# The opening of a block: modulation columns closed pair by pair, with two chunks of the first norm behind each

## What was changed

The first tile of `ada_w` is asked for ahead of x. The sum of squares is taken from x as it lands (tokens on partitions, features along the row) by ScalarE with an accumulator, and GpSimd multiplies each row by its rstd. TensorE turns these rows a second time, two chunks at a time. The tiles are fetched in the order 0, 4, 1, 5, 2, 6, 3, 7 into four slots; tile p holds the shift of chunks 2p and 2p+1, tile 4+p their scale. After each pair its columns are closed, and its two chunks go through ScalarE (both the float32 value and the rounded high part) and VectorE (low part); the last two chunks' float32 values are made by VectorE. TensorE's work for the modulation and the turned rows stands between the products of the projection's first tile, ahead of chunks 2, 4 and 6. The last of the eight tiles is halved: VectorE takes four row blocks, TensorE four. The first weight tile of the projection is asked for behind the second modulation tile, the second behind the last. The 8 products that kept TensorE busy ahead of the projection (`kept_busy`, 16 recorded) are gone. The transposes to X, with their copies, stay.

```diff
@@ load_parts @@
+        act.wait_ge(x_in, 16)
+        for b in range(NB):
+            act.activation(xr[:, b, :], xt[:, b, :], ACT.Square, accum_out=squares_of[:, b:b + 1])
+        act.preload_act_table_set(EXP_AND_LOG)
+        act.drain()
+        act.wait_ge(params_out, 1)
+        act.activation(logs, squares_of, ACT.Ln, bias=st.eps_col(1e-6), scale=1.0 / D)
+        act.drain()
+        act.activation(rstd, logs, ACT.Exp, scale=-0.5).then_inc(rstd_in, 1)
         for c in range(KC):
             act.wait_ge(xt_turned, c + 1)
             act.activation(st.X[:, c, :], st.PS[:, c % 4, :], ACT.Copy).then_inc(x_out, 1)
...
+        pool.wait_ge(rstd_in, 1)
+        for b in range(NB):
+            pool.tensor_scalar(xr[:, b, :], xt[:, b, :], rstd[:, b:b + 1], 1.0, ALU.mult, ALU.mult).then_inc(scaled, 1)
@@ opening_parts, in place of modulation_parts and first_norm_parts @@
+    ORDER = [n for p in range(PAIRS) for n in (p, PAIRS + p)]
+    BY_PE, BY_BOTH, HALF = (1, 2), 7, KC // 2
...
+    @credits.sync
+    def _(sp):
+        fetch_first(sp, 0)
...
     @part.sync
     def _(sp):
+        fetch_first(sp, 1)
...
+    def turn_rows(pe, c):
+        if c >= 2:
+            pe.wait_ge(hi_in, c - 1)
+            if c - 2 >= DVE_FROM:
+                pe.wait_ge(y_in, c - 1 - DVE_FROM)
+        for b in range(NB):
+            mm = pe.transpose(TURNED(c)[:, b * P:(b + 1) * P], load.rows[:, b, c * P:(c + 1) * P], st.ident)
+        mm.then_inc(turned, 1)
...
     @part.tensor
     def _(pe):
+        pe.wait_ge(load.c_act, 1)
+        add_up(pe, 0)
+        add_up(pe, 4).then_inc(pair_summed, 1)
+        pe.wait_ge(*load.rows_in)
+        turn_rows(pe, 0)
+        turn_rows(pe, 1)
+        pe.wait_ge(copied, 1)
+        whole(pe, 1)
+
+    def among_chunks(pe, k):
+        if k == 2:
+            turn_rows(pe, 2)
+            turn_rows(pe, 3)
+            add_up(pe, 5).then_inc(pair_summed, 1)
+            whole(pe, 2)
+            add_up(pe, 6).then_inc(pair_summed, 1)
+        elif k == 4:
+            turn_rows(pe, 4)
+            turn_rows(pe, 5)
+            add_up(pe, 3)
+            pe.wait_ge(gain_in, PAIRS - 1)
+            products(pe, BY_BOTH, range(HALF, KC))
+        elif k == 6:
+            add_up(pe, BY_BOTH).then_inc(pair_summed, 1)
+            turn_rows(pe, 6)
+            turn_rows(pe, 7)
...
+    @part.vector
     def _(dve):
+        dve.wait_ge(load.c_act, 1)
+        add_tile(dve, 0)
+        add_tile(dve, 4)
+        dve.wait_ge(*load.first_turned)
         dve.tensor_copy(st.params[:, 0:P], st.PS[:, 7, 0:P])
+        dve.drain().then_inc(copied, 1)
+        pair_of_columns(dve, 0)
+        low(dve, 0)
+        low(dve, 1)
+        add_tile(dve, 5)
+        pair_of_columns(dve, 1)
+        add_tile(dve, 6)
+        low(dve, 2)
+        low(dve, 3)
+        pair_of_columns(dve, 2)
+        add_tile(dve, 3)
+        add_tile(dve, 7)
+        low(dve, 4)
+        low(dve, 5)
+        pair_of_columns(dve, 3)
...
+            act.activation(hi[c], TURNED(c), ACT.Identity, bias=shift[:, c:c + 1],
+                           scale=gain[:, c:c + 1]).then_inc(hi_in, 1)
...
@@ first_steps @@
-            dq.beside_load = lambda sp, i, p: mod_products.second_slot_free(sp) if p == 0 else [small_loads(sp), *(load_later(sp, n) for n in beside[1])]
+            dq.beside_load = lambda sp, i, p: [fetch_first(sp, j) for j in range(2, 8)] if p == 0 else \
+                [small_loads(sp), *(load_later(sp, n) for n in beside[1])]
             dq.by_pairs = True
-            dq.kept_busy = 8
+            dq.within = lambda pe, i, p, k: among_chunks(pe, k) if p == 0 else None
```

More of the change, by code:

```diff
@@ L238, in load_parts @@
     (cleared, lam_in, heads_in, rows_in, x_in, turned, params_out, xt_turned, x_out,
-     lam_done, c_in, c_act, squares_in, first_rows_in, others_in) = sems(
+     lam_done, c_in, c_act, squares_in, first_rows_in, others_in, rstd_in, scaled) = sems(
         nc, ctx, "ld", "cleared lam_in heads_in rows_in x_in turned params_out xt_turned x_out lam_done c_in c_act "
-                 "squares_in first_rows_in others_in")
+                 "squares_in first_rows_in others_in rstd scaled")
     rows = st.A[:, 22:24, :].rearrange("p c (s n) -> p (c s) n", s=4)
     xt = st.A[:, 2:10, :].rearrange("p (b c) n -> p b (c n)", b=NB)
+    xr = st.A[:, 10:18, :].rearrange("p (b c) n -> p b (c n)", b=NB)
+    squares_of, logs, rstd = (st.cols[:, n * NB:(n + 1) * NB] for n in range(3))
     lam = st.extra[:, 1, :].rearrange("p (v n) -> p v n", n=64)
@@ L394, in _, with opening_parts @@
         dve.tensor_scalar(st.subln, col(st, "diff_subln_g", 0), 1.0 - LAMBDA_INIT, None, ALU.mult)
-    part.eps_in = params_out, 1
+    part.rows = xr
+    part.rows_in = scaled, NB
     return part, small_loads, beside_weights, columns, lam_part
-def modulation_parts(nc, st, t, c_act, first_turned, norm_sum):
+def opening_parts(nc, st, t, load, hi, lo, scratch):
     ctx = ExitStack()
-    SLOT = lambda s: st.raw_slot(s) if s < 2 else LATER_SLOT(s - 2)
-    LATER_SLOT = lambda s: st.spare[:, 4 * s:4 * s + 4, :].rearrange("p c (h n) -> p (c h) n", h=2)
-    N, BY_PE = 4, (2, 5)
+    N, ROUNDS, PAIRS = 4, 2, 4
+    SLOT = lambda s: st.spare[:, 4 * s:4 * s + 4, :].rearrange("p c (h n) -> p (c h) n", h=2)
+    ORDER = [n for p in range(PAIRS) for n in (p, PAIRS + p)]
+    BY_PE, BY_BOTH, HALF = (1, 2), 7, KC // 2
+    by_dve = [0, 4, 5, 6, 3, 7]
+    assert sorted([*by_dve, *BY_PE]) == sorted(ORDER)
     landed = sems(nc, ctx, "ada", " ".join(f"landed{s}" for s in range(N)))
     free = sems(nc, ctx, "ada", " ".join(f"free{s}" for s in range(N)))
-    asked, added, by_pe, later_added, later_summed = sems(
-        nc, ctx, "ada", "asked added by_pe later_added later_summed")
+    asked, added, pair_summed, gain_in, copied, later_added, later_summed = sems(
+        nc, ctx, "ada", "asked added pair_summed gain copied later_added later_summed")
+    turned, y_in, hi_in, lo_in = sems(nc, ctx, "n1", "turned y hi lo")
     first = 2 * D // TW
     later = 5 * D // TW - first
-    rounds, by_dve = first // N, [n for n in range(first) if n not in BY_PE]
     silu_c = st.small[:, 8:8 + KC]
@@ L420, in modulation_parts, with fetch, fetch_first, load_later @@
     odd_sum = st.extra[:, 0, 0:TW]
+    BANK = lambda n, b: 6 if (n, b) == (BY_BOTH, 1) else 6 + n % PAIRS % 2
+    column = lambda n, b: st.PS[:, BANK(n, b), 2 * n + b:2 * n + b + 1]
+    TURNED = lambda c: st.PS[:, 4 + c % 2, :]
+    y = lambda c: scratch[:, c % 4, :]
+    DVE_FROM = KC - 2
+    gain, shift = st.gain, st.mod
     w = t["ada_w"][0].rearrange("(k p) n -> p k n", p=P)
-    part, credits, rest, later_v = (Part(c) for c in (ctx, *(ExitStack() for _ in range(3))))
+    part, credits, later_v = (Part(c) for c in (ctx, *(ExitStack() for _ in range(2))))
     assert later % N == 0
-    def load(sp, slot, s, turn, c0):
+    def fetch(sp, s, turn, c0):
         sp.wait_ge(free[s], turn + 1)
         sp.sem_inc(asked, 1)
-        sp.dma_start(slot, w[:, :, ds(c0, TW)]).then_inc(landed[s], 16)
+        sp.dma_start(SLOT(s), w[:, :, ds(c0, TW)]).then_inc(landed[s], 16)
+    def fetch_first(sp, j):
+        fetch(sp, j % N, j // N, ORDER[j] * TW)
+    def load_later(sp, n):
+        fetch(sp, n % N, n // N + ROUNDS, (first + n) * TW)
+    def wait_landed(e, n):
+        j = ORDER.index(n)
+        e.wait_ge(landed[j % N], 16 * (j // N) + 16)
+        return j % N
+    @credits.sync
+    def _(sp):
+        fetch_first(sp, 0)
     @part.sync
     def _(sp):
[L432 to L443, removed]
+        fetch_first(sp, 1)
     @credits.gpsimd
@@ L448, in _, with add_up @@
             pool.nop().then_inc(free[s], 1)
+    def turn_rows(pe, c):
[6 more added lines that the diff above has]
+        mm.then_inc(turned, 1)
+    def add_up(pe, n):
+        pe.wait_ge(added, by_dve.index(n) + 1)
+        for b in range(2):
+            for odd in range(2):
+                mm = pe.matmul(column(n, b), sums[:, 2 * by_dve.index(n) + odd, b * P:(b + 1) * P], st.ones[:, 0:1],
+                               start=(odd == 0 and n != BY_BOTH), stop=(odd == 1))
+                if n == BY_BOTH and b == 0 and odd == 0:
+                    mm.then_inc(free[ORDER.index(n) % N], 1)
+        return mm
@@ L450, in _, with products, whole @@
+    def products(pe, n, ks):
+        s = wait_landed(pe, n)
+        for b in range(2):
+            for k in ks:
+                mm = pe.matmul(column(n, b), SLOT(s)[:, k, b * P:(b + 1) * P], silu_c[:, k:k + 1],
+                               start=(k == ks[0]), stop=(k == KC - 1 and len(ks) == KC))
+        return mm, free[s]
+    def whole(pe, n):
+        mm, freed = products(pe, n, range(KC))
+        mm.then_inc(freed, 1)
     @part.tensor
     def _(pe):
-        column = lambda n, b: st.PS[:, 6, 2 * n + b:2 * n + b + 1]
@@ L485, in accumulate @@
+    def accumulate(dve, tile, even, odd, ks=range(KC)):
+        for k in ks:
             a = odd if k % 2 else even
```

(73 more changed lines are left out.)

## The computation

```python
mod = silu(c) @ ada_w[l] + ada_b[l]
shift, scale = mod[0:1024], mod[1024:2048]    # the first two of six
h = rms_norm(x, mix_norm_g[l]) * (1 + scale) + shift
proj = h @ w_in[l]                            # 1024 x 3072
...
```

## Baseline

| what | us |
|---|---|
| time before, median of 3 | 2567.2 (2563.83 to 2569.71) |
| the profiled execution, its own time | 2569.36 |
| its span in the trace | 2567.6 |
| TensorE busy | 2501.3 (97%) |
| VectorE busy | 1353.1 (53%) |
| ScalarE busy | 662.4 (26%) |
| GpSimd busy | 1552.0 (60%) |
| first product of the projection starts | 49.84 |

### One profiled run, no edit

One profiled execution on the slowest core, in us unless ns is written; L12 is line 12 of the kernel. 1 busy time (PEld: TensorE's weight loads), 2 busy tenths in 40 slices (PEclk: granted clock), 3 DMA queues, 4 the chain that ended last, 5 costly groups with the idle time before them and its releaser, 6 DMA issues.

```text
span 2567.6 us, 30691 instructions
## 1 busy us (share of the span) xinstructions
PE 2501.3 (97%) x11098; PEld 1983.5 (77%) x11098; DVE 1353.1 (53%) x1921; ACT 662.4 (26%) x1093; POOL 1552.0 (60%) x1055
## 2 busy tenths in 40 slices
PE   7999999999999999999999999999999999999998
PEld 6875688888877776688876886867888877788876
DVE  5975683211379999968304335344256233633542
ACT  3106621100254334421113104133013221310101
POOL 2640256666779988677742765634765466666663
PEclk8999999999999999999999999999999999999999
DMA  9720132333323222122320221321332123233321
GB/s 291 232 94 1 48 121 95 99 99 98 98 66 99 82 82 82 53 89 92 99 98 17 99 98 52 99 66 50 99 99 66 50 82 99 82 96 92 94 88 61
DMA packets 224234, 231.48 MB, mean 90 GB/s; under 512 B 12306, under 2 KB 213875, under 8 KB 223993
## 3 DMA queue, kind: packets, MB, share of 16 engines
q1 hardware_dynamic: 221196, 229.35, 28.2%
q10 hardware_dynamic: 2924, 0.66, 0.1%
HBM read 227.89 MB, written 2.10 MB: 90 GB/s over the span
## 4 chain that ended last, share of the span: by engine, by line
PE 86%; DVE 7%; DVEq 2%; ACT 2%; POOLq 1%; issue 1%; POOL 1%; DMA 1%; ACTq 0%; SPq 0%
PE PS L1547 65%; PE PS L1491 7%; DVE PS L3243 3%; PE PS L1352 3%; PE PS L2145 1%; DVEq L3245 1%; PE PS L2347 1%; PE PS L2364 1%; PE PS L2136 1%; DVE PS L3287 1%; PE PS L2732 1%; PE PS L1010 1%; DMA spare<-in_ada_w 1%; PE PS L1786 0%; POOL Wl L1465 0%
## 5 line engine op out<-in xcount | busy, mean ns | idle before, releaser
L1465 POOL TENSOR_TENSOR Wl<-raw,Wh 128x512 fp32r<-128x512 f32 (+1 forms) x764 | 1030.3, 1380 | 28.1 <-issue 0.5
L1459 POOL TENSOR_SCALAR Wh<-raw 128x2048 fp32r<-128x2048 f32 (+1 forms) x195 | 368.0, 1888 | 808.2 <-issue 367.0
L1547 PE MATMUL PS<-Hh,Wh 128*128 128x512 f32 x1936 | 763.6, 394 | 28.3 <-POOL Wl L1465 19.4
L1547 PE MATMUL PS<-Hl,Wh 128*128 128x512 f32 x1936 | 756.7, 391 | 0.0
L1547 PE MATMUL PS<-Hh,Wl 128*128 128x512 f32 x1936 | 756.5, 391 | 0.0
L1547 PEld LDWEIGHTS PS<-Hh,Wh 128*128 128x128 f32 x1936 | 364.8, 188 | 116.5 <-POOL Wl L1465 18.9
L1547 PEld LDWEIGHTS PS<-Hh,Wl 128*128 128x128 f32 x1936 | 365.0, 189 | 77.6
L1547 PEld LDWEIGHTS PS<-Hl,Wh 128*128 128x128 f32 x1936 | 365.2, 189 | 76.5 <-issue 1.7
L1547 PE MATMUL PS<-Bh,Wh 128*128 128x512 f32 x640 | 249.9, 390 | 2.1 <-POOL Wl L1465 2.1
L1547 PE MATMUL PS<-Bl,Wh 128*128 128x512 f32 x640 | 249.7, 390 | 0.0
L1547 PE MATMUL PS<-Bh,Wl 128*128 128x512 f32 x640 | 249.7, 390 | 0.0
(11 more groups left out here) (521 smaller groups left out, 3052.8 us busy)
## 6 DMA issues: line engine op xcount, KB each, us to landing
raw<-in_w_in SPq DMA_DIRECT2D x44, 1024.0 KB, 5.5
raw<-in_w_ff SPq DMA_DIRECT2D x32, 1024.0 KB, 5.3
raw<-in_conv_w_in SPq DMA_DIRECT2D x24, 1024.0 KB, 5.2
raw<-in_ret_w_in SPq DMA_DIRECT2D x24, 1024.0 KB, 5.1
spare<-in_ada_w SPq DMA_DIRECT2D x20, 1024.0 KB, 8.0
raw<-in_w_up SPq DMA_DIRECT2D x20, 1024.0 KB, 5.4
raw<-in_w_out SPq DMA_DIRECT2D x8, 1024.0 KB, 4.9
raw<-in_conv_w_out SPq DMA_DIRECT2D x8, 1024.0 KB, 5.0
```

The source lines that it names most:

```text
L1459: pool.tensor_scalar(st.Wh[0:rows, slot, k, 0:cols], st.raw_slot(slot)[0:rows, k, 0:cols], 1.0, 1.0, ALU.mult, ALU.mult)
L1465: ins = pool.tensor_tensor(st.Wl[0:rows, slot, k, 0:cols], st.raw_slot(slot)[0:rows, k, 0:cols], st.Wh[0:rows, slot, k, 0:cols].bitcast(F3 ...
L1547: mm = pe.matmul(out, lhs, rhs, start=(k == parts[0][0] and n == 0), stop=(k == parts[-1][0] and n == 2))
```

## Timing with the edit

The edit cost 0.58% of the run time.

The changed kernel takes 2583.25 us (median of 6 runs, 2581.09 to 2586.72), the kernel before 2569.11 us beside it (6 runs, 2563.83 to 2573.33). The ratio is 1.0058, with a 95% interval of 1.0044 to 1.0072: slower by 14 us. The profiled execution took 2584.69 us, its span is 2582.9 us. Both the 2571 us of the prediction and the upper end of its range, 2580, were too low.

What follows compares the result with a forecast made beforehand. The prediction took a chain ending in the projection's first product as the bound: its first tile would end near 64 us, 3 us later, plus 1 us for half clock, giving 2571 us, between 2562.5 and 2580.

Steps and rivals of the forecast that it cites:

- the right place: Opening: a chain ending in the projection's first product bounds the stretch; only what moves the first tile's end, 61.0 us, counts.
- rstd and the parameter rows: Opening: x lands about 13.3 us, rstd is ready near 19.5, parameter columns are turned only near 24 us.
- The third and fourth tile of VectorE: Modulation loop: VectorE adds its third tile at 30 to 34 us, its fourth, after two TensorE waits, at 39 to 42.5.
- The fifth tile beside GpSimd's split: Modulation loop: VectorE's fifth tile meets the second weight tile's splitting, additions take 1.5 us instead of 0.47, ending near 51.
- Half pace, the step that failed: TensorE in the opening: with gaps and one-column products it may run chunks at half clock; 1 us added.
- The first tile of products: Projection's first tile (48 products): ends near 64 us, 3 us later than before.
- The way to the other side: Opening: waits overlap better, TensorE's own work binds, about 32 us from 24 us; tile ends at 56, time 2562; faster 0.18.

Runs made afterwards that it cites:

- Fillers of 128 columns: Changed kernel plus useless float32 products of 128 columns in four of TensorE's waits: 2580.22 us, ratio 1.0038 to the kernel before.

## Looking back

### Why the prediction was wrong

The prediction read the right place, and its forecast pointed the right way (with a chance of only 0.40 for slower), but it sized the loss at 3 to 4 us where it is 14. The measure below is the start of the next stage, the one behind the projection's first 192 products: 94.47 us in the kernel before, 108.61 in the changed one.

- **rstd and the parameter rows.** Scale factor of the rows (rstd) and turned parameters were predicted near 19.5 and 24 us; measured 19.3 and 23.8. Right, and also right that VectorE would stand idle behind its second tile (19.5 to 27 us but for one copy). With the first tile fetched behind x again, rstd came 2 us earlier, but VectorE's second tile ran beside GpSimd, and the kernel took 2583.61 us, the same; what x's later landing costs alone stays open.
- **The third and fourth tile of VectorE.** Predicted at 30 to 34 and 39 to 42.5; measured 32.9 to 36.4 and 42.0 to 46. Both about 3 us late. The third stands behind TensorE's sums at half pace (3.2 us for 16) and behind two subtractions that took 3.12 instead of 1.29 us beside GpSimd's first split, a collision that the prediction didn't have. The fourth waits for TensorE, which ran the first 12 products at half pace.
- **The fifth tile beside GpSimd's split.** The collision was named, and the end of the tile put near 51 us. Measured: 48.45 to 57.3 us, 8.9 us for work of 3.7. With the split held back until VectorE was through, the six additions fell from 6.52 to 2.79 us, the next stage started 5.4 us earlier, and the kernel took 2577.05 us. The Trainium skill, page "SBUF — State Buffer", section "SBUF: two separate sides", says that VectorE and GpSimd take a shared pair of ports by an exclusive lock, where one blocks and doesn't share; an addition of 1.33 us beside the split against 0.48 alone agrees with it.
- **Half pace, the step that failed.** The prediction granted that TensorE "may also run chunks at half clock" and added 1 us. It ran at half pace from its first work at 13.3 us to 38.5, from 45.3 to 52.2, from 59.0 to 65.8 and from 69.2 to 76.0 us, much of it on the chain: 6.6 us for a tile that takes 3.7 at full pace, 4.4 and 5.1 us for pairs of chunks that take 2.8. With TensorE's single-column products made 128 columns wide, their number unchanged, those 4.4 us became 2.76 and the next stage started 6.4 us earlier (2579.35 us in all). So the term put at 1 us is worth about 6; 1.8 of them came because VectorE's fifth tile started 3.5 us earlier and met less of the split (7.1 us instead of 8.9).
- **The first tile of products.** Predicted to end near 64 us. It ends near 75: the next stage starts at 108.61, and 144 products of 0.232 us stand before that, as they did in the kernel before (61.0 us). Of the 11 us too few, 6 stand ahead of the end of VectorE's fifth tile (57.3 instead of 51), 5 behind it (18 us to the end of the products instead of 13).
- **The way to the other side.** TensorE's own work of 32 us was counted at full pace. At the pace that it had, that way was shut. (The time that the prediction gave it, 2562, also lies just outside its own range of 2562.5 to 2580.)

The main cause of the measured outcome: the change starts products 14.5 us earlier, at 35.3, but ties them to a chain from pair to pair that passes through VectorE and TensorE where both are slow. VectorE's tile runs into GpSimd's split, and TensorE runs at half pace behind single-column products and waits. With the split held back and the single columns widened together, the next stage started at 97.08 instead of 108.61 us: 11.5 of the 14.1 us. The whole kernel then took 2575.82 us, so of the 14.1 us of the whole time only 7.4 came back; in the one execution traced, 3.2 us of the rest were lost in later stages with the same code, for a reason that wasn't found. The other 2.6 us of the start are, by an estimate from rows, the clock's last fall (1.5 us) and two collisions of the held split with VectorE (0.5 us each); none was tested alone. That the products stand inside the chain isn't the main cause: they stood there in this run too, and with all of TensorE's modulation work put ahead of them the kernel took 2582.72 us.

The kernel before had half pace too, up to 16.6, from 20.0 to 30.2 and from 40.5 to 50.7 us, but there the chain was short and nearly all of the 192 products came behind it at full pace. Its fall at 40.5 us shows the single columns alone (stretch, then busy time of TensorE, its weight loads, VectorE, ScalarE and GpSimd, then the granted clock):

```profile
35.40:40.40 5.00, 5.00 (x48) 5.00 (x47) 2.71 (x7) 2.57 (x3) 2.14 (x2) 1.00 0.13 38
40.60:45.60 5.00, 5.00 (x25) 5.00 (x25) 0.00 (x0) 0.00 (x0) 4.67 (x5) 0.50 0.92 307
```

TensorE is busy throughout with single-column products, and the clock falls between the two stretches. Waits do it as well. In the kernel with 128 columns TensorE waited from 47.6 to 52.0 us behind products and transposes, and the clock was 0.50 from 52.4 us. The Trainium skill, page "TensorE: Matmul & The Clock Gate", section "HAM oscillation — how this bites in real kernels", describes a loop whose waits let the clock fall in every round. That fall agrees with it, and so does the granted clock of 0.50 in the two microseconds behind the wait of 2.8 us in the kernel with both edits.

### What to carry to other kernels

Starting an engine earlier is worth nothing if its last piece comes later: follow the piece that comes last, here the last pair of chunks. Spreading dense products among waits and single-column work can cost them the full clock, so count them at half pace where the work between is as thin as here. Before an addition on VectorE comes to stand on the chain, look at what GpSimd reads and writes at that time; holding a split back by a few microseconds, where its tile isn't wanted yet, cost one wait and gave 6 us. Where the profile's clock column has no record yet, compare the spacing of like instructions.

### What the runs showed of the hardware

- With TensorE busy throughout, the granted clock fell to 0.50 amid single-column products (kernel before, at 40.5 us), and 20 us of single columns and transposes without a break ran at 0.50 in the kernel that put this work ahead of the products. With 128 columns and the same number, the pace came back within the first such tile (5.31 us instead of 6.62), and the 12 products of 512 columns behind it took 2.76 instead of 4.38 us.
- The clock column read 1.00 until 38.5 us in the changed kernel, where transposes, sums and products ran at half pace (the first seven of 12 products 0.43 us apart). The trace's first record of the clock is at 38.5 us; ahead of it the column says nothing.
- Fillers of 128 columns restored or kept the pace for what stood right behind them (156 products in 35.66 instead of 38.36 us), and not for products with a few microseconds of single columns between (12 products still took 5.00 us).
- Beside GpSimd's float32 subtractions of 128x512 an addition of VectorE (128x256) took 1.33 us instead of 0.48, and two subtractions of 128x512 took 3.12 us instead of 1.29.
